# Gate and up matrices of the experts as three one-pass products of high and low parts

## The chip, the cores and the metric

The kernel runs on one core of a Trainium2 chip. The metric is the device time of one execution in microseconds (us). Before the change it is 1403.93 us, the median of 3 runs (1400.19 to 1405.15).

## What is computed

The reference is a two-layer encoder on 512 tokens of width 1024, all float32. Layer 0 mixes with attention, layer 1 with a convolution module; each layer then has a mixture of 16 experts, of which every token uses two. The experts are what the change touches:

```python
def moe(x, w_router, router_bias, w_gate, w_up, w_down):
    ...
    for e in range(N_EXPERTS):                              # 16
        hid = jax.nn.silu(xt @ w_gate[e]) * (xt @ w_up[e])  # 512x1024 @ 1024x512
        y = y + gates[:, e:e + 1] * (hid @ w_down[e])       # 512x512 @ 512x1024
    return y.reshape(b, s, d)
```

## The kernel before

The kernel computes an expert only for the tokens that were routed to it. GpSimd gathers up to 128 token rows of 4 KB from DRAM (an indirect DMA, L1770), TensorE turns them into feature order (rows_T, L807), ScalarE and VectorE copy one half each to SBUF (rows_copy), and TensorE multiplies them with the gate and the up matrix (gate_up, L810): 8 float32 matmuls of 128x512 each, and each float32 matmul stands in the trace as two records. SiLU (ScalarE, L1119) and the product (hidden, VectorE, L1493) give 128x512 hidden values, TensorE transposes them (hidden_T, L825) and multiplies them with the down matrix (down, L828). GpSimd then scatters the 128x1024 result to the array Y in DRAM (L1783).

The down matrix is already multiplied in another form. ScalarE copies it into a tile of a one-pass type (down_hi, the high part, L980 called from hidden_copy), VectorE subtracts that from the matrix and writes what is left, the low part, over the matrix in its ring slot (low_parts, L1503), and the hidden values are split in the same way (L1125 and L1498). The product is then three one-pass matmuls: high by high, high by low, low by high.

The matrices arrive through a ring of 6 slots of 2 MB. SyncE issues the load of chunk c when TensorE has finished chunk c-6 (L548 to 557). TensorE takes the work of an expert e in the order gate_up(e), rows_T(e+1), down(e-1), hidden_T(e). ScalarE, VectorE and GpSimd each have their own queue written out by hand and wait on counted semaphores. GpSimd's queue is, expert by expert:

```python
for e in (2, 3):
    gather(e + 2, i * 2 + (e + 2), i)
    scatter(e, i * 2 + e, i)
```

So the gather for expert e+1 stands in this queue right behind the scatter of expert e-2, and that scatter waits until both halves of the result of down(e-2) are copied out of PSUM (rows_out: ScalarE L1138, VectorE L1509). Ahead of each of the two DMAs GpSimd copies one column of row numbers (L1760), an SBUF to SBUF copy of 128x1.

## Time and profile before

| | |
|---|---|
| median of 3 runs | 1403.93 us |
| span of the profiled execution | 1403.2 us |
| TensorE busy | 1252.2 us (89%) |
| VectorE busy | 641.5 us (46%) |
| ScalarE busy | 377.8 us (27%) |
| GpSimd busy | 173.0 us (12%) |
| DMA, mean over the span | 200 GB/s, 280.65 MB |

The profile counts the span from the first to the last instruction; nothing else of the profiled execution is given, and the median of the runs is 0.7 us above its span. Two stretches, from about 345 to 691 us and from about 1009 to 1360 us, are the experts of the two layers, half of the whole span. A line with "<-" names what an engine waited for. "arena" and "ring" are the SBUF tensors in which most tiles lie; "ps" is PSUM.

### The profile page before, as it was taken

Reading aid. Unit: us, or ns where it says so; the run is one execution under the profiler, and the core shown is the slowest. Engines: PE = TensorE matmul, PEld = TensorE weight load, DVE = VectorE, ACT = ScalarE, POOL = GpSimd, SP = SyncE. Lnnn points to the kernel's source line nnn. Section 1 sums busy time; section 2 is a strip of 40 time slices with the busy share of each in tenths; the row PEclk is TensorE's granted clock in tenths of the full one; section 3 lists DMA queues with packets and bytes.
Section 4 is the critical chain, followed back from the end, with each engine's and each line's share of the span. In section 5 each row is a group of like instructions: output and inputs, shape, how many; then the busy total and the mean of one; then the engine's idle time right before and its main releaser. Section 6 shows DMA issues by size and latency. Waiting matters only on the chain.

```text
span 1403.2 us, 12585 instructions
## 1 busy us (share of the span) xinstructions
PE 1252.2 (89%) x4421; PEld 745.6 (53%) x4421; DVE 641.5 (46%) x1024; ACT 377.8 (27%) x603; POOL 173.0 (12%) x198
## 2 busy tenths in 40 slices
PE   6999999995999999999619999889599999999960
PEld 5799766553466556556314444335445555655540
DVE  5222145443542333334283999944444333333327
ACT  4221155312232332233142111130213223223312
POOL 3000000001010111111071000000101111111104
PEclk9999999996999999999858999989699999999985
DMA  9653410214488988999830110201459898899613
GB/s 266 218 187 120 183 58 1 90 43 175 176 323 334 335 322 333 337 339 310 296 139 30 60 60 11 110 0 53 165 184 323 319 332 321 325 340 331 252 41 156
DMA packets 60161, 280.65 MB, mean 200 GB/s; under 512 B 8593, under 2 KB 11329, under 8 KB 51748
## 3 DMA queue, kind: packets, MB, share of 16 engines
q1 hardware_dynamic: 42864, 234.89, 46.3%
q0 software_dynamic: 13696, 31.32, 6.6%
q10 hardware_dynamic: 3556, 13.87, 2.8%
q8 instruction: 26, 0.43, 0.1%
q14 instruction: 19, 0.15, 0.0%
HBM read 273.52 MB, written 28.02 MB: 215 GB/s over the span
## 4 chain that ended last, share of the span: by engine, by line
PE 74%; DVE 16%; DMA 6%; issue 2%; ACT 1%; POOL 0%; POOLq 0%; SPq 0%; ACTq 0%; DVEq 0%
PE ps L595 68%; DVE arena L1683 8%; DMA arena<-xs,arena 4%; PE ps L807 2%; PE ps L698 2%; DVE x_tok L1631 1%; PE ps L825 1%; DVE x_tok L1634 1%; DMA Y<-arena 1%; DVE mv L1623 1%; DMA arena<-Y 1%; DMA arena<-in_x_dram 1%; PE ps L604 1%; DVE stats L1347 0%; DVE stats L1348 0%
## 5 line engine op out<-in xcount | busy, mean ns | idle before, releaser
L595 PE MATMUL ps<-ring,arena 128*128 128x512 f32 x1152 | 507.8, 600 | 8.1 <-ACT arena L1248 6.5
L595 PEld LDWEIGHTS ps<-ring,arena 128*128 128x128 f32 x1152 | 219.0, 193 | 273.2 <-issue 271.6
L980 ACT ACTIVATE arena<-ps 128x512 f32<-128x512 f32 (+3 forms) x73 | 42.5, 585 | 408.2 <-PE ps L807 231.9
L1503 DVE TENSOR_TENSOR ring_part<-ring,down_hi 128x1024 fp32r<-128x1024 f32 x128 | 148.6, 1220 | 8.1 <-ACT down_hi L980 8.1
L1493 DVE TENSOR_TENSOR arena<-ps,arena 128x512 f32<-128x512 f32 x32 | 22.1, 691 | 228.1 <-issue 151.9
L980 ACT ACTIVATE down_hi<-ring 128x1024 fp32r<-128x1024 f32 x128 | 124.3, 1046 | 0.0
L1683 DVE SCALAR_TENSOR_TENSOR arena<-arena 128x512 f32<-128x512 f32 x181 | 121.1, 745 | 0.0
L595 PE MATMUL ps<-x_feat,ring 128*128 128x512 f32 x256 | 114.0, 605 | 0.3 <-issue 0.3
L595 PE MATMUL ps<-down_hi,hidT_hi 128*128 128x512 f32 x256 | 105.1, 410 | 6.0 <-DVE ring_part L1503 6.0
L595 PE MATMUL ps<-down_hi,hidT_lo 128*128 128x512 f32 x256 | 101.9, 398 | 0.0
L595 PE MATMUL ps<-ring_part,hidT_hi 128*128 128x512 f32 x256 | 101.7, 397 | 0.0
L1783 POOL DMA_INDIRECT Y<-arena x32 | 33.4, 1045 | 529.0 <-DVE arena L1509 495.2
L1509 DVE COPY arena<-ps 128x512 f32<-128x512 f32 x32 | 22.1, 690 | 153.1 <-PE ps L595 153.1
L595 PE MATMUL ps<-arena 128*128 128x4 bf16 (+5 forms) x358 | 85.6, 376 | 4.2 <-DVE arena L1437 3.9
L595 PEld LDWEIGHTS ps<-x_feat,ring 128*128 128x128 f32 x256 | 49.7, 194 | 63.0 <-issue 62.5
L595 PE MATMUL ps<-x_hi,ring_part 128*128 128x512 f32 x288 | 71.7, 403 | 3.0 <-DVE ring_part L1282 3.0
L595 PEld LDWEIGHTS ps<-x_hi,ring_part 128*128 128x128 f32 x288 | 56.2, 196 | 15.8 <-issue 3.8
L595 PEld LDWEIGHTS ps<-arena 64*128 64x128 f32 (+2 forms) x358 | 41.4, 155 | 42.9 <-issue 37.5
L595 PEld LDWEIGHTS ps<-down_hi,hidT_hi 128*128 128x128 f32 x256 | 49.3, 193 | 16.3 <-issue 6.9
L1282 DVE TENSOR_TENSOR ring_part<-ring,ring_part 128x1024 fp32r<-128x1024 f32 x24 | 29.1, 1221 | 62.5 <-ACT ring_part L980 62.4
L595 PE MATMUL ps<-ring,x_feat 128*128 128x512 f32 x128 | 55.6, 594 | 0.4 <-ACT x_feat L980 0.4
L595 PEld LDWEIGHTS ps<-down_hi,hidT_lo 128*128 128x128 f32 x256 | 49.2, 192 | 10.8
(189 smaller groups left out, 1239.8 us busy)
## 6 DMA issues: line engine op xcount, KB each, us to landing
ring<-in_w_gate_dram SPq DMA_DIRECT2D x32, 2048.0 KB, 9.4
ring<-in_w_up_dram SPq DMA_DIRECT2D x32, 2048.0 KB, 8.8
ring<-in_w_down_dram SPq DMA_DIRECT2D x32, 2048.0 KB, 9.3
ring<-in_w_pw_dram SPq DMA_DIRECT2D x6, 2048.0 KB, 10.4
ring<-in_w_in_attn_dram SPq DMA_DIRECT2D x5, 2048.0 KB, 13.7
arena<-Y ACTq DMA_DIRECT2D x16, 512.0 KB, 7.1
bias_rep<-bias_one ACTq DMA_DIRECT2D x1, 4608.0 KB, 18.0
ring<-in_w_out_attn_dram SPq DMA_DIRECT2D x2, 2048.0 KB, 11.0
```

What stands on the lines that cost most here:

```text
L595: return pe.matmul(out_, lhsT, rhs, start=first, stop=last)
L604: ins = pe.transpose(ps[6 + half][:, k * P:(k + 1) * P], x_tok[:, t, 4 * half + k::8], ident[:, :])
L698: ins = pe.transpose(ps[4 + n % 2][:, P * (b - b0):P * (b - b0 + 1)], probs[:, u % 4, P * b:P * (b + 1)], ident[:, :])
L807: ins = pe.transpose(ps[2 + half][:, k * P:(k + 1) * P], xg[:, par, 4 * half + k::8], ident[:, :])
L825: ins = pe.transpose(ps[4][:, k * P:(k + 1) * P], hid[:, k * P:(k + 1) * P], ident[:, :])
L980: return act.activation(out_, in_, ACT.Copy)
L1282: tt(lo, w, hi.bitcast(F32), ALU.subtract).then_inc(S["w_lo"], 1)
L1493: tt(hid, ps[1][:, :], sig, ALU.mult).then_inc(m["hid"], 1)
L1503: tt(slot_part(c, KE)[:, k, :], slot(c, KE)[:, k, :], down_hi[:, k, :].bitcast(F32), ALU.subtract).then_inc(m["dn_lo"], 1)
L1509: dve.tensor_copy(y_sb[:, e % 2, 512:1024], ps[6][:, :]).then_inc(m["y_cpV"], 1)
L1683: ins = stt(sums[j % 2], u[:, j:j + SEQ], taps[:, c, j:j + 1], sums[j % 2], ALU.mult, ALU.add)
L1783: pool.indirect_dma_start(out=Y[l], out_offset=bass.IndirectOffsetOnAxis(ap=curs[:, 2 + par:3 + par], axis=0), in_=y_sb[:, par, :], in_off ...
```

## The change

The gate and the up matrix are multiplied as the down matrix is. ScalarE makes the high part of each half matrix (weight_high), VectorE the low part in place (weight_low), and so it is with the gathered rows (rows_high, rows_low); gate_up has three one-pass matmuls for each float32 one. The high parts lie in turn in two buffers of one matrix each, so the high half h of chunk p waits for TensorE to finish half h of chunk p-2. The rows in feature order have one buffer for the high and one for the low part where there were two whole buffers. Both halves of an expert's result are now copied out of PSUM by ScalarE, and in its queue they stand behind the high parts of the next up matrix and of the hidden values. At the start of each layer's experts VectorE's routing work is interleaved with low parts.

```diff
-        xgT = at(32, 2 * D).rearrange("p (b k n) -> p b k n", b=2, k=KD)
+        xgT = at(32, D).rearrange("p (k n) -> p k n", k=KD)
+        xgT_hi = one_pass_at("xgT_hi", arena_base + 32 * 1024, D).rearrange("p (k n) -> p k n", k=KD)
+        xgT_lo = one_pass_at("xgT_lo", arena_base + 36 * 1024, D).rearrange("p (k n) -> p k n", k=KD)
...
-        down_hi = one_pass_at("down_hi", arena_base, 4096).rearrange("p (k n) -> p k n", k=KE)
+        HALF = CH // 2
+        even_hi = x_hi.rearrange("p k n -> p (k n)")
+        odd_hi = one_pass_at("odd_hi", arena_base, CH)
+        first_up_hi = [one_pass_at(f"first_up_hi{h}", arena_base + kib * 1024, HALF) for h, kib in enumerate((63, 40))]
+        def hi_half(p, h):
+            if p == 1:
+                return first_up_hi[h]
+            return (odd_hi if p % 2 else even_hi)[:, HALF * h:HALF * (h + 1)]
...
-                            if which == 2:
-                                m.wait(sp, "dn_mm", 2 * (n - 2) + 2, i, 4)
-                            else:
-                                m.wait(sp, "gu_mm", 2 * (n - 1) + which + 1, i, 4)
+                            m.wait(sp, "w_mm", 2 * (c - base - SLOTS + 1), i, 12)
...
-                    c = base + (3 * e - 1 if e else 0)
-                    for half in range(2):
-                        filled(pe, c + half, i)
-                        for k in range(KD):
-                            ins = mm(ps[half][:, :], xgT[:, e % 2, k, :], slot(c + half)[:, k, :], k == 0, k == KD - 1)
-                        ins.then_inc(m["gu_mm"], 1)
+                    for half, p in enumerate((gate_at(e), up_at(e))):
+                        w_lo = slot_part(base + p)
+                        for h in range(2):
+                            m.wait(pe, "e_lo", 2 * p + h + 1, i, 12)
+                            w_hi = hi_half(p, h).rearrange("p (k n) -> p k n", k=4)
+                            for k in range(4 * h, 4 * h + 4):
+                                mm(ps[half][:, :], xgT_hi[:, k, :], w_hi[:, k - 4 * h, :], k == 0, False)
+                                mm(ps[half][:, :], xgT_hi[:, k, :], w_lo[:, k, :], False, False)
+                                ins = mm(ps[half][:, :], xgT_lo[:, k, :], w_hi[:, k - 4 * h, :], False, k == KD - 1)
+                            ins.then_inc(m["w_mm"], 1)
...
-                    for k in range(KE):
-                        m.wait(pe, "dn_hi", KE * e + k + 1, i, 2 * KE)
-                        m.wait(pe, "dn_lo", KE * e + k + 1, i, 2 * KE)
-                        for half in range(2):
-                            n = slice(half * 512, (half + 1) * 512)
-                            terms = [(hidT_hi, down_hi), (hidT_hi, w_lo), (hidT_lo, down_hi)]
-                            for a, (x_part, w_part) in enumerate(terms):
-                                ins = mm(ps[5 + half][:, :], x_part[:, k, :], w_part[:, k, n],
-                                         k == 0 and a == 0, k == KE - 1 and a == 2)
-                            if k == KE - 1:
-                                ins.then_inc(m["dn_mm"], 1)
+                    p = down_at(e)
+                    w_lo = slot_part(base + p, KE)
+                    for h in range(2):
+                        m.wait(pe, "e_lo", 2 * p + h + 1, i, 12)
+                        w_hi = hi_half(p, h).rearrange("p (k n) -> p k n", k=2)
+                        for k in range(2 * h, 2 * h + 2):
+                            for half in range(2):
+                                n = slice(half * 512, (half + 1) * 512)
+                                mm(ps[5 + half][:, :], hidT_hi[:, k, :], w_hi[:, k - 2 * h, n], k == 0, False)
+                                mm(ps[5 + half][:, :], hidT_hi[:, k, :], w_lo[:, k, n], False, False)
+                                ins = mm(ps[5 + half][:, :], hidT_lo[:, k, :], w_hi[:, k - 2 * h, n], False, k == KE - 1)
+                        ins.then_inc(m["w_mm"], 1)
...
+                def rows_high(e, i=None):
+                    for half in range(2):
+                        m.wait(act, "xt_mm", 2 * e + half + 1, i, 4)
+                        copy(xgT_hi[:, 4 * half:4 * half + 4, :], ps[2 + half][:, :].rearrange("p (k n) -> p k n", k=4))\
+                            .then_inc(m["xt_hi"], 1)
+                def weight_high(p, h, i=None):
+                    if h == 0:
+                        filled(act, base + p, i)
+                    if p == 3:
+                        m.wait(act, "idx_mm", len(STAGES))
+                    elif p >= 2:
+                        m.wait(act, "w_mm", 2 * (p - 2) + h + 1, i, 12)
+                    copy(hi_half(p, h), slot(base + p, 1)[:, 0, HALF * h:HALF * (h + 1)]).then_inc(m["e_hi"], 1)
...
-                    copy(y_sb[:, e % 2, 0:512], ps[5][:, :]).then_inc(m["y_cpA"], 1)
+                    for half in range(2):
+                        copy(y_sb[:, e % 2, 512 * half:512 * (half + 1)], ps[5 + half][:, :]).then_inc(m["y_cp"], 1)
+                def expert(e, i=None):
+                    if e >= 2:
+                        rows_out(e - 2, i)
+                    for h in range(2):
+                        weight_high(down_at(e - 1), h, i)
+                    silu(e, i)
+                    for h in range(2):
+                        weight_high(gate_at(e + 1), h, i)
+                    rows_high(e + 1, i)
+                    for h in range(2):
+                        weight_high(up_at(e + 1), h, i)
+                    hidden_high(e, i)
...
-                silu(1)
-                rows_copy(2)
-                rows_out(0)
-                hidden_copy(1)
...
+                def weight_low(p, h, i=None):
+                    m.wait(dve, "e_hi", 2 * p + h + 1, i, 12)
+                    n = slice(HALF * h, HALF * (h + 1))
+                    tt(slot_part(base + p, 1)[:, 0, n], slot(base + p, 1)[:, 0, n], hi_half(p, h).bitcast(F32),
+                       ALU.subtract).then_inc(m["e_lo"], 1)
...
-                    dve.tensor_copy(y_sb[:, e % 2, 512:1024], ps[6][:, :]).then_inc(m["y_cpV"], 1)
...
+                def expert(e, i=None):
+                    for h in range(2):
+                        weight_low(down_at(e - 1), h, i)
+                    weight_low(gate_at(e + 1), 0, i)
+                    hidden(e, i)
+                    weight_low(gate_at(e + 1), 1, i)
+                    rows_low(e + 1, i)
+                    for h in range(2):
+                        weight_low(up_at(e + 1), h, i)
+                    hidden_low(e, i)
+                for h in range(2):
+                    weight_low(gate_at(0), h)
+                slots(l, 1)
+                rows_low(0)
+                for h in range(2):
+                    weight_low(up_at(0), h)
+                slots(l, 2)
                 rest_of_routing(l)
...
-                rows_copy(1)
-                low_parts(0)
-                hidden(1)
-                rows_copy(2)
-                rows_out(0)
-                low_parts(1)
...
+                for h in range(2):
+                    weight_low(gate_at(1), h)
+                rows_from_slots(l, 1)
+                rows_low(1)
+                hidden_low(0)
+                for h in range(2):
+                    weight_low(up_at(1), h)
+                expert(1)
...
-                    m.wait(pool, "y_cpA", e + 1, i, 2)
-                    m.wait(pool, "y_cpV", e + 1, i, 2)
+                    m.wait(pool, "y_cp", 2 * e + 2, i, 4)
```

ScalarE, one expert at the same place of the loop. Before: SiLU (L1119), rows_copy and rows_out (both arena<-ps), then the hidden values and four quarters of the down matrix.

```order
L1119 ACTIVATE arena<-ps 128x512
L980 ACTIVATE arena<-ps 128x512 x2
L980 ACTIVATE hidT_hi<-ps 128x512
L980 ACTIVATE down_hi<-ring 128x1024 x4
L1119 ACTIVATE arena<-ps 128x512
```

Now, with the loop's branch between two experts (L1135 is SiLU, odd_hi and x_hi are the two buffers of high parts, xgT_hi is the rows, arena<-ps x2 is rows_out):

```order
L986 ACTIVATE hidT_hi<-ps 128x512
L1178 REGISTER_ALU
L1178 COMPARE_AND_BRANCH
L986 ACTIVATE arena<-ps 128x512 x2
L986 ACTIVATE odd_hi<-ring 128x2048 x2
L1135 ACTIVATE arena<-ps 128x512
L986 ACTIVATE x_hi<-ring 128x2048 x2
L986 ACTIVATE xgT_hi<-ps 128x512 x2
L986 ACTIVATE odd_hi<-ring 128x2048 x2
L986 ACTIVATE hidT_hi<-ps 128x512
```

Where rows_out stood ahead of the high parts of one matrix and of the hidden values, it now stands behind the high parts of the up matrix and the hidden values, and there are six high halves of 2048 elements to an expert where there were four pieces of 1024.

VectorE, one expert, before: hidden, rows_copy, rows_out, the low hidden values, the four low pieces of down.

```order
L1493 TENSOR_TENSOR arena<-ps,arena 128x512
L1485 COPY arena<-ps 128x512
L1509 COPY arena<-ps 128x512
L1498 TENSOR_TENSOR hidT_lo<-ps,hidT_hi 128x512
L1503 TENSOR_TENSOR ring_part<-ring,down_hi 128x1024 x4
```

Now:

```order
L1507 TENSOR_TENSOR ring_part<-ring,odd_hi 128x2048 x2
L1507 TENSOR_TENSOR ring_part<-ring,x_hi 128x2048
L1515 TENSOR_TENSOR arena<-ps,arena 128x512
L1507 TENSOR_TENSOR ring_part<-ring,x_hi 128x2048
L1500 TENSOR_TENSOR xgT_lo<-ps,xgT_hi 128x512 x2
L1507 TENSOR_TENSOR ring_part<-ring,odd_hi 128x2048 x2
L1519 TENSOR_TENSOR hidT_lo<-ps,hidT_hi 128x512
```

rows_out (L1509) is gone from VectorE, and the two-input subtractions have grown from 4 pieces of 1024 to 6 of 2048 elements per partition. GpSimd's queue is the same in both kernels.

## Rows read from the trace of the kernel before

**Rows 1.** The chain that ended last: start us, length us, what.

```profile
387.19 0.89 PE ps L807 x8
...
640.40 13.73 PE ps L595 x32
654.14 0.89 PE ps L807 x8
...
1051.56 0.88 PE ps L807 x8
...
1321.41 0.89 PE ps L807 x8
```

**Rows 2.** Stretches by time: length, busy by engine, PEclk, DMA share, GB/s.

```profile
408.63:429.16 20.53, 20.53 (x69) 11.86 (x69) 7.40 (x8) 6.09 (x9) 3.74 (x4) 1.00 0.90 333
```

**Rows 3.** The chain through one late gather of the second layer.

```profile
1113.28 1.16 PE ps L807 x8
...
1119.95 0.70 DVE arena L1509
...
1121.51 0.18 POOL Y L1783
...
1122.53 0.71 POOL arena L1760
...
1124.20 9.94 DMA arena<-xs,arena
...
1135.34 5.49 PE ps L595 x24
```

**Rows 4.** Groups by form: line engine op, tiles, shape, count, busy us, mean ns.

```profile
L1503 DVE TENSOR_TENSOR ring_part<-ring,down_hi 128x1024 fp32r<-128x1024 f32 x128 | 148.6, 1220 | 8.1 <-ACT down_hi L980 8.1
L980 ACT ACTIVATE down_hi<-ring 128x1024 fp32r<-128x1024 f32 x128 | 124.3, 1046 | 0.0
...
L980 ACT ACTIVATE arena<-ps 128x512 f32<-128x512 f32 x66 | 39.3, 597 | 401.5 <-PE ps L807 231.9 <-PE ps L595 163.8 <-PE ps L666 5.7
...
L1498 DVE TENSOR_TENSOR hidT_lo<-ps,hidT_hi 128x512 fp32r<-128x512 f32 x32 | 22.1, 691 | 11.8 <-ACT hidT_hi L980 11.8
```

**Rows 5.** Gathers (L1770), issue to landing: layer 1, layer 2, one with idle DMA engines.

```profile
DMA to landing us min/median/max: 5.9/6.4/8.2
DMA to landing us min/median/max: 6.1/9.1/11.0
DMA to landing us min/median/max: 4.2/4.2/4.2
```

**Rows 6.** Issues of SyncE in the second layer: start us, us, what.

```profile
1119.94 0.38 SPq L556 DMA_DIRECT2D ring<-in_w_down_dram  x1
1127.42 0.33 SPq L556 DMA_DIRECT2D ring<-in_w_gate_dram  x1
```

**Rows 7.** GpSimd and VectorE side by side: start us, us, what.

```profile
347.68 0.20 POOL L1760 COPY arena<-arena 128x1 int32<-128x1 int32 x1
...
642.59 0.70 POOL L1760 COPY arena<-arena 128x1 int32 x1
...
642.02 1.23 DVE L1503 TENSOR_TENSOR ring_part<-ring,down_hi 128x1024 fp32r<-128x1024 f32 x1 [0.25 <-ACT down_hi L980]
...
643.16 1.22 DVE L1503 TENSOR_TENSOR ring_part<-ring,down_hi 128x1024 fp32r<-128x1024 f32 x1
```

**Rows 8.** TensorE at the end of the first layer's experts.

```profile
679.99 0.60 PE L825 MATMUL ps<-ident,arena 128*128 128x128 f32 x4
683.59 0.47 PE L595 MATMUL ps<-down_hi,hidT_hi 128*128 128x512 f32 x1 [3.00 <-DVE ring_part L1503]
```

**Rows 9.** The stretch after it, in the columns of rows 2.

```profile
684.00:690.00 6.00, 6.00 (x21) 4.75 (x20) 2.84 (x3) 1.00 (x2) 0.00 (x0) 0.72 0.98 374
```

**Rows 10.** VectorE at the start of the first layer's experts.

```profile
352.81 0.69 DVE L1485 COPY arena<-ps 128x512 f32<-128x512 f32 x1 [7.51 <-PE ps L807]
353.42 7.68 DVE L1437 TENSOR_TENSOR arena<-slot_bf,arena 128x3584 bf16<-128x3584 bf16 x2
```

More of the change, by code:

```diff
@@ L475, in item_views, with gate_at, up_at, down_at @@
             return tiles_of({"q": qT, "k": kT, "vT": vgT}[kind][:, what, :], pair), in_tiles(bank, pair)
[L477 to L478 removed]
+        def gate_at(e):
+            return 3 * e - 1 if e else 0
+        def up_at(e):
+            return 3 * e if e else 1
+        def down_at(e):
+            return 47 if e == 15 else 3 * e + 4
         ITEM_END = {c: max(n for n, it in enumerate(ITEMS) if it[2] == c) + 1 for c in range(6)}
@@ L1447, in rest_of_routing @@
                 m = L[l]
-                slots(l, 1)
-                slots(l, 2)
                 link(tt(mtmp, m0, scores_s, ALU.mult))
@@ L1499, in low_parts @@
                         .then_inc(m["ht_lo"], 1)
-                    c = down_chunk(l, e)
-                    for k in range(KE):
-                        m.wait(dve, "dn_hi", KE * e + k + 1, i, 2 * KE)
-                        tt(slot_part(c, KE)[:, k, :], slot(c, KE)[:, k, :], down_hi[:, k, :].bitcast(F32), ALU.subtract).then_inc(m["dn_lo"], 1)
-                def rows_out(e, i=None):
-                    m.wait(dve, "dn_mm", 2 * e + 2, i, 4)
-                    if e >= 2:
-                        m.wait(dve, f"s_done{e % 2}", 16 * (e // 2), i, 16)
-                    dve.tensor_copy(y_sb[:, e % 2, 512:1024], ps[6][:, :]).then_inc(m["y_cpV"], 1)
@@ L1511, in experts @@
-                rows_copy(0)
+                def expert(e, i=None):
[5 more added lines that the diff above has]
+                    rows_low(e + 1, i)
+                    for h in range(2):
+                        weight_low(up_at(e + 1), h, i)
+                    hidden_low(e, i)
+                for h in range(2):
+                    weight_low(gate_at(0), h)
@@ L1512, in experts @@
+                slots(l, 1)
+                rows_low(0)
+                for h in range(2):
+                    weight_low(up_at(0), h)
+                slots(l, 2)
                 rest_of_routing(l)
                 hidden(0)
-                rows_copy(1)
-                low_parts(0)
-                hidden(1)
-                rows_copy(2)
-                rows_out(0)
-                low_parts(1)
-                hidden(2)
-                rows_copy(3)
-                rows_out(1)
-                low_parts(2)
@@ L1525, in experts @@
-                with dve.Fori(0, ROUNDS - 1) as i:
-                    for e in (3, 4):
-                        hidden(e, i)
-                        rows_copy(e + 1, i)
-                        rows_out(e - 1, i)
-                        low_parts(e, i)
-                for e in (13, 14):
-                    hidden(e)
-                    rows_copy(e + 1)
-                    rows_out(e - 1)
-                    low_parts(e)
+                for h in range(2):
+                    weight_low(gate_at(1), h)
@@ L1536, in experts @@
+                rows_from_slots(l, 1)
+                rows_low(1)
+                hidden_low(0)
+                for h in range(2):
+                    weight_low(up_at(1), h)
+                expert(1)
+                with dve.Fori(0, ROUNDS) as i:
+                    for e in (2, 3):
+                        expert(e, i)
+                expert(14)
+                for h in range(2):
+                    weight_low(down_at(14), h)
                 hidden(15)
-                rows_out(14)
@@ L1538, in experts @@
-                low_parts(15)
-                rows_out(15)
+                for h in range(2):
+                    weight_low(down_at(15), h)
+                hidden_low(15)
             def more_tiles(l):
@@ L1600, in more_tiles @@
                         for half in range(2):
-                            last = dve.tensor_copy(xgT[:, 0, 4 * half:4 * half + 4, :],
+                            last = dve.tensor_copy(xgT[:, 4 * half:4 * half + 4, :],
                                                    ps[2 + half][:, :].rearrange("p (k n) -> p k n", k=4))
```

109 lines of the change are left out of this document (38 added, 71 removed).

## The prediction

> **What bounds the kernel now.** I read the page's forty slices first: TensorE is full in both expert stretches and the DMA engines nearly so. The chain that ended last then gives the cadence. rows_T(2) begins at 387.19 us and rows_T(15) at 654.14, thirteen experts later: 266.95 us; in the second layer it is 1051.56 to 1321.41, 269.85 us [rows 1]. Together 536.8 us for 26 periods, 20.65 each. Inside a clean period the engine never rests: 20.53 of 20.53 us busy, against 7.40 for VectorE and 6.09 for ScalarE, with the DMA engines at 0.90 and 333 GB/s [rows 2]. The largest piece is gate and up, 32 records in 13.73 us [rows 1]; down is 24 one-pass matmuls in 5.49 us, 0.229 each [rows 3].
>
> One chain lies close behind. In the second layer some periods end on the DMA of a gather. From rows_T at 1113.28: down follows and ends 6.65 us later, VectorE has the result copied at +7.37, the scatter is issued at +8.23, GpSimd's column copy begins at +9.25, the gather is issued at +10.92 and lands 9.94 us later, at +20.86, and the next rows_T was waiting for it [rows 3]. In the first layer the median gather took 6.4 us, so it landed at about +17.3, some 3 us before it was wanted [rows 5].
>
> **What the change removes.** Gate and up become 48 one-pass matmuls: 48 x 0.229 = 10.98 us for 13.73, that is 2.75 us less per expert. If TensorE stayed the bound the period would be 20.53 - 2.75 = 17.8 us.
>
> **What it adds on ScalarE and VectorE.** Neither 2048-wide operation is in the trace. ScalarE's copy of 1024 is 1.046 us, of 512 from PSUM 0.597 [rows 4]: by the slope 1.94 us for 2048, at most 2 x 1.046 = 2.09. VectorE's subtraction is 1.220 for 1024 and 0.691 for 512: 2.28 by the slope, at most 2.44. Per expert ScalarE then has 6 x 1.94 + 6 x 0.597 (two of rows, two of the result, SiLU, hidden) = 15.2 us, VectorE 6 x 2.28 + 4 x 0.69 = 16.4 us. Both fit into 17.8 us, VectorE with 1.4 to spare.
>
> **What it moves, the term that decides.** rows_out leaves VectorE and goes behind weight_high(up) and hidden_high in ScalarE's queue. Counted from the start of rows_T: down ends at +6.65 as now. The second high half of the up matrix waits for just that (chunk p-2 is this down matrix), so it runs from +6.7 to +8.6. hidden_high follows to +9.2, the two result copies to +10.3 (pieces on one engine overlap by 0.05 to 0.1). The result is ready at +10.3 instead of +7.37, 2.95 us later. GpSimd's queue is unchanged, so scatter, column copy and gather follow: gather issued at +13.9, against +10.92. Behind the gather waits rows_T, and behind that TensorE's whole queue, down included, which starts the next turn of the same loop. So the period is 13.9 + landing, if that exceeds 17.8: it does from a landing of 3.9 us on, and even a gather with idle DMA engines took 4.2 [rows 5]. The wait on the gather takes TensorE's place as the bound in every period.
>
> How long is a landing then? Known: 5.9 to 8.2, median 6.4, in layer 1; 6.1 to 11.0, median 9.1, in layer 2; 4.2 on idle engines [rows 5]. What shares the engines is the weight traffic. SyncE loads the down slot at +6.7 and the gate slot at +14.1 of this period [rows 6]; a gather issued at +10.9 sends most rows before the gate load. Now the gate slot comes free after half of 10.98: +7.1 + 5.5 = +12.6, ahead of the gather at +13.9, so the gather competes with the gate load from its first row, and the up load follows. Against that stands that longer periods leave the engines more idle time. I take 8.0 us, between the two medians, and keep 6 and 11 for the range. Period: 13.9 + 8.0 = 21.9 us.
>
> Two smaller terms come on top. First, GpSimd's column copy takes 0.20 us alone and took 0.70 from 642.59, when VectorE was in a subtraction from 642.02 to about 643.2: it ended just after that [rows 7]. Ahead of the gather the copy now starts at about +12.2, and VectorE begins the low half of the next down matrix at +12.2 too (its high half follows rows_out on ScalarE, 1.94 us). If VectorE is first the copy waits up to 2.3 us, if not nothing: I take 0.4, with 0 and 2.3 as ends. The Trainium skill (SBUF — State Buffer, "Who interferes with whom") has it that a VectorE instruction with two SBUF inputs and a GpSimd instruction that reads SBUF exclude each other for the whole instruction; the row agrees, and by that rule the wait scales with the longer pieces.
>
> Second, the clock. After a rest of 3.00 us TensorE's granted clock fell: 0.72 on average over 684 to 690 us [rows 8, 9], that is some 3.4 us at the lower of its levels, 1.7 us lost. The new rest is 21.9 - 17.8 = 4 us per expert, so the loss may come in every period, and it falls on down, which is on the loop. I take 0.5 us, the ends are 0 and 1.7. In sum 22.8 us a period.
>
> **Start and end of the stretches.** At the start VectorE's first two low halves (4.6 us) lie in its wait of 7.51 us for rows_T; one slots piece of 3.84 comes before rows_low instead of after the copy [rows 10], which makes gate_up(0) about 1.7 us late; gate_up(0) and gate_up(1) save 5.5, and about 2.3 of that goes to low parts ahead of gate_up(1): -1.5 us. At the end gate_up(15) saves 2.75; the rest of 3.00 us before down(15) becomes about 1.5, as its low parts are done in advance and only hidden_high and hidden_low remain; with that the clock's 1.7 us are kept; the second result copy on ScalarE costs 0.5. Some -6 us. For two layers -15 us. Nothing else in the program is touched.
>
> **Sum.** 26 x 22.8 = 592.8, less 536.8: +56.0; less 15: +41. On the profiled execution's span of 1403.2 that is 1444.2, and with the 0.7 us by which the median lies above it 1445 us. The point from which the sign turns is a period of 20.65 + 15/26 = 21.2 us, an effective landing of 7.3 us with all additions: not far off.
>
> **The rivals.** (a) The gathers stay as quick as in layer 1: 13.9 + 6.4 = 20.3 us, without loss by lock or clock (a rest of 2.5 us). 26 x 20.3 - 536.8 - 15 = -24: 1380 us, faster. For it: periods as long as now mean DMA load as now. Against it: half the gathers of layer 2 were slower under the same load. (b) The loop does not bind, as ScalarE gets to the result earlier than I lay out or the landing is far shorter; then TensorE's 17.8 us hold, or the DMA engines: 333 GB/s x 20.53 us is 6.84 MB an expert, and at the 374 GB/s of the busiest stretch [rows 9] 18.3 us. 26 x 17.8 or 18.3 gives 1315 to 1328 us. For it: busy sums alone allow it. Against it: the queue orders. The Trainium skill (SBUF — State Buffer, "A bandwidth-pool intuition that's wrong") gives about 358 GB/s from HBM for one core; at that rate the period would be 19.1 us and the time about 1349, though this trace shows 374. I give that 3 in 100 within (b). (c) Everything adds up: landing 10.5, copy blocked 1, clock 1.0, 26.4 us a period; 1403.9 + 26 x 5.75 - 15 = 1538; halfway to it lies 1490. For it: landings of 11.0 us are in the trace with less traffic beside them [rows 5]; against: TensorE's rest thins out the weight loads. (d) The change does not do what it says, TensorE not gaining its 2.75 us: then the gather loop still sets the period, and only start and end lose their six savings of 2.75 us: 1461.
>
> **Chances.** Forecast 0.54, (a) 0.20, (b) 0.12, (c) 0.10, (d) 0.04. What can be told from no change here is 0.5%, 7 us: periods of 20.9 to 21.5. Part of the forecast's lower side lies there and below. Faster 0.29, same 0.07, slower 0.64. The likeliest case's own range is 1400 to 1490; since (a) has the other sign, the range goes from 1368 to 1495, leaving out (b) and the worst of (c).
>
> **What would show it.** In the profile after: TensorE's share of busy time falls, rows_T has an idle time of 2.5 to 5 us before it, released by the gather's DMA, in 13 periods of each layer; gate and up show 48 records of 0.23 us pitch; ScalarE's second result copy ends about 3.6 us after down; the gather's median landing is 7 to 9 us; GpSimd's column copy sometimes takes 2 us. It is wrong if rows_T(3) to rows_T(15) follow each other without rest (then (b)), if the rest stands before gate_up or down and is released by VectorE, or if landings are at 6.4 us (then (a)).

## The result: 12.5% slower, outside the range

| | before | after |
|---|---|---|
| median of the runs beside each other | 1402.06 us (4 runs) | 1576.61 us (4 runs, 1569.60 to 1585.11) |
| ratio, with its 95% interval | | 1.1248 (1.1191 to 1.1305) |
| span of the profiled execution | 1403.2 us | 1567.2 us |
| mean granted TensorE clock | 0.936 | 0.875 |

The forecast was 1445 us with a range up to 1495. The direction was right, the size was not: the loss is 175 us instead of 41, and even the worst rival, (c) with 1538 us, lies below it.

The page of the changed kernel, first the busy time and instructions of each engine, then TensorE, its granted clock and the DMA engines in forty slices, then the chain that ended last by engine, then the costliest groups that matter here (busy us, mean ns of one, idle time before them and what ended it):

```profile
span 1567.2 us, 13863 instructions
PE 1220.2 (78%) x4933; PEld 883.1 (56%) x4933; DVE 923.3 (59%) x1088; ACT 643.8 (41%) x731; POOL 309.9 (20%) x198
...
PE   7999999957777777677719999796777687767770
...
PEclk9999999968897978888959999897788899888895
DMA  9734302044685756748840202004376767675704
...
PE 49%; DMA 19%; DVE 15%; issue 7%; POOL 5%; ACT 4%; POOLq 1%; ACTq 0%; SPq 0%; DVEq 0%
...
L1507 DVE TENSOR_TENSOR ring_part<-ring,x_hi 128x2048 fp32r<-128x2048 f32 x96 | 219.5, 2290 | 86.8 <-ACT x_hi L986 86.7
L986 ACT ACTIVATE x_hi<-ring 128x2048 fp32r<-128x2048 f32 x96 | 183.7, 1918 | 96.2 <-PE ps L602 96.2
L813 PE MATMUL ps<-ident,arena 128*128 128x128 f32 x256 | 56.4, 391 | 205.6 <-DMA arena<-xs,arena 205.6
L1781 POOL COPY arena<-arena 128x1 int32 (+1 forms) x64 | 125.0, 1953 | 67.8 <-DVE arena L1491 67.7
```

TensorE is no longer full in the two expert stretches, its clock falls there, and the DMA engines, nearly full before, stand at 0.4 to 0.8. The row of L813 says where the time went: TensorE stood idle ahead of rows_T for 205.6 us, all of it behind a gather's DMA. The chain gives 19% to DMA.

Period by period it is the same. rows_T(2) starts at 391.96 us and rows_T(15) at 745.51; in the second layer it is 1139.42 to 1491.03. That is 705.2 us for 26 periods, 27.12 each, against 20.65 [rows 1]: +168.4 us. All the rest of the program together is 4.4 us shorter. One stretch from rows_T(3) to rows_T(15), in the columns of [rows 2] (TensorE, weight load, VectorE, ScalarE, GpSimd, clock, DMA share, GB/s):

```profile
419.09:745.51 326.42, 244.42 (x1008) 199.68 (x1009) 194.96 (x120) 174.31 (x144) 93.54 (x48) 0.84 0.65 247
```

Per period of these twelve TensorE works 20.4 us of 27.2, VectorE 16.2, ScalarE 14.5; the clock is 0.84 and the DMA engines move 247 GB/s. No engine is full: this is a loop of waits. One turn of it, as the chain of waits of the changed kernel shows it (start, us, what; the rows left out are issue times of queues):

```profile
487.39 12.64 DMA arena<-xs,arena
...
500.07 1.97 PE ps L813 x8
502.05 7.46 PE ps L602 x24
...
511.36 0.57 ACT hidT_hi L986
511.93 0.98 ACT arena L986 x2
...
513.78 1.02 POOL Y L1803
...
514.80 2.29 POOL arena L1781
...
517.92 8.90 DMA arena<-xs,arena
...
526.87 1.33 PE ps L813 x5
```

The reader is to hold this against [rows 3], the same chain before. rows_T 1.97 us instead of 1.16, down 7.46 instead of 5.49, the result copied at +12.8 from the start of rows_T instead of +7.4, the column copy 2.29 instead of 0.71, the gather issued at +17.85 instead of +10.92, and its landing 8.9 us later. The loop is the one that was forecast, but nearly every link is longer than in the forecast.

### The profile page after: what moved, and what is told of

Same layout as the page of the kernel before. It is cut to its first block, busy times and chain, and to the rows that moved or that the text cites. A ratio compares the mean times of both kernels' runs of the same rounds, so it can differ in the third digit from the quotient of the medians.

```text
span 1567.2 us, 13863 instructions
## 1 busy us (share of the span) xinstructions
PE 1220.2 (78%) x4933; PEld 883.1 (56%) x4933; DVE 923.3 (59%) x1088; ACT 643.8 (41%) x731; POOL 309.9 (20%) x198
## 4 chain that ended last, share of the span: by engine, by line
PE 49%; DMA 19%; DVE 15%; issue 7%; POOL 5%; ACT 4%; POOLq 1%; ACTq 0%; SPq 0%; DVEq 0%
PE ps L602 43%; DMA arena<-xs,arena 17%; DVE arena L1704 7%; POOL arena L1781 4%; PE ps L813 3%; ACT arena L986 2%; PE ps L705 1%; ACT hidT_hi L986 1%; DVE x_tok L1652 1%; DVE x_tok L1655 1%; DMA Y<-arena 1%; DVE mv L1644 1%; POOL Y L1803 1%; DMA arena<-Y 1%; DVE ring_part L1507 1%
## 5 line engine op out<-in xcount | busy, mean ns | idle before, releaser
L1507 DVE TENSOR_TENSOR ring_part<-ring,x_hi 128x2048 fp32r<-128x2048 f32 x96 | 219.5, 2290 | 86.8 <-ACT x_hi L986 86.7
L1507 DVE TENSOR_TENSOR ring_part<-ring,odd_hi 128x2048 fp32r<-128x2048 f32 x92 | 210.4, 2290 | 84.9 <-ACT odd_hi L986 84.9
L986 ACT ACTIVATE x_hi<-ring 128x2048 fp32r<-128x2048 f32 x96 | 183.7, 1918 | 96.2 <-PE ps L602 96.2
L813 PE MATMUL ps<-ident,arena 128*128 128x128 f32 x256 | 56.4, 391 | 205.6 <-DMA arena<-xs,arena 205.6
L986 ACT ACTIVATE odd_hi<-ring 128x2048 fp32r<-128x2048 f32 x92 | 176.4, 1920 | 85.1 <-PE ps L602 85.1
L602 PE MATMUL ps<-ring_part,xgT_hi 128*128 128x512 f32 x512 | 202.2, 395 | 0.0
L813 PEld LDWEIGHTS ps<-ident,arena 128*128 128x128 f32 x256 | 45.5, 213 | 216.8 <-DMA arena<-xs,arena 216.7
L1781 POOL COPY arena<-arena 128x1 int32 (+1 forms) x64 | 125.0, 1953 | 67.8 <-DVE arena L1491 67.7
L602 PE MATMUL ps<-x_hi,xgT_hi 128*128 128x512 f32 x256 | 105.0, 410 | 12.5 <-DVE xgT_lo L1500 12.5
L602 PEld LDWEIGHTS ps<-ring_part,xgT_hi 128*128 128x128 f32 x512 | 98.4, 192 | 19.9
L602 PE MATMUL ps<-x_hi,xgT_lo 128*128 128x512 f32 x256 | 102.8, 402 | 0.0
L602 PE MATMUL ps<-odd_hi,xgT_hi 128*128 128x512 f32 x240 | 94.9, 395 | 0.0
```

The costliest lines, as they stand in the source:

```text
L602: return pe.matmul(out_, lhsT, rhs, start=first, stop=last)
L813: ins = pe.transpose(ps[2 + half][:, k * P:(k + 1) * P], xg[:, par, 4 * half + k::8], ident[:, :])
L986: return act.activation(out_, in_, ACT.Copy)
L1507: tt(slot_part(base + p, 1)[:, 0, n], slot(base + p, 1)[:, 0, n], hi_half(p, h).bitcast(F32), ALU.subtract).then_inc(m["e_lo"], 1)
L1781: chain(pool.tensor_copy(dst, tab[:, e:e + 1] if isinstance(e, int) else tab[:, bass.ds(e, 1)]))
```

## The experiments

Two numbers make up a period here: the offset, from the start of rows_T to the issue of the gather, and the landing, from there to the last row. All experiments are read by them, as means over the same 26 periods, worked out from the starts and landings in each trace.

| kernel | time us | span us | period | offset | landing |
|---|---|---|---|---|---|
| before | 1402 | 1403.2 | 20.65 | 10.83 | 7.6 |
| after | 1576.6 | 1567.2 | 27.12 | 17.06 | 10.0 |
| e1 result first | 1549.5 | 1547.4 | 26.15 | 14.89 | 11.2 |
| e3 pieces of 1024 | 1520.5 | 1518.0 | 25.38 | 15.46 | 9.9 |
| e6 up load held | 1520.8 | 1518.7 | 25.01 | 16.82 | 8.2 |
| e10 e1 with e6 | 1491.2 | 1489.0 | 23.93 | 14.35 | 9.5 |
| e9 28 idle matmuls | 1560.4 | 1558.1 | 26.78 | 15.84 | 10.4 |
| e4 56 idle matmuls | 1649.2 | 1646.9 | 30.22 | 14.99 | 9.7 |
| b3 kernel before, result late | 1549.3 | 1547.3 | 25.76 | 18.47 | 7.3 |
| e2 gather first | 1325.9 | 1323.6 | 17.73 | off the path | 11.7 |
| e11 e2 with e3 | 1318.5 | 1320.1 | 17.73 | off the path | 11.1 |
| b1 kernel before, gather first | 1398.3 | 1399.3 | 20.53 | off the path | 6.8 |

e1, e3, e4, e6, e9, e10 and b3 have one execution each, so I compare their spans with the changed kernel's 1567.2 us, trace against trace. That execution is the quickest of its four, whose spans lie between 1567.2 and 1582.8 us, so some 15 us between single executions mean nothing here; the period, the offset and the landing tell more than the total.

**Is it the gather's loop at all?** In e2_gather_first GpSimd issues each gather one expert earlier, ahead of the scatter that waits for the result. Nothing else changes.

```diff
+                gather(2, 2)
                 for e in (0, 1):
-                    gather(e + 2, e + 2)
+                    gather(e + 3, e + 3)
                     scatter(e, e)
...
-                with pool.Fori(0, ROUNDS) as i:
+                with pool.Fori(0, ROUNDS - 1) as i:
...
                     for e in (2, 3):
-                        gather(e + 2, i * 2 + (e + 2), i)
+                        gather(e + 3, i * 2 + (e + 3), i)
                         scatter(e, i * 2 + e, i)
```

> The changed kernel with one edit on GpSimd: each gather stands one place earlier in its queue, ahead of the scatter that it stood behind, so it is issued a period before its rows are wanted. Theory: TensorE's rest before rows_T is gone, the period falls from 27.1 us to TensorE's 17.8 or what the DMA engines allow, 18.3 to 19.1: 1320 to 1360 us. Rival (the other engines or the weight loads cannot keep up): the period stays above 21 us and the time above 1420, with TensorE then waiting before gate_up or down for VectorE's low parts.

Measured: 1325.9 us (4 runs), 0.9463 (0.9438 to 0.9489) of the kernel before on the same chip. Twelve periods of e2, in the columns above, and the landings of eleven gathers in it:

```profile
406.86:619.62 212.76, 212.76 (x1010) 177.66 (x1008) 192.64 (x121) 171.78 (x144) 91.05 (x47) 1.00 0.99 382
...
DMA to landing us min/median/max: 10.1/12.4/12.7
```

TensorE is busy for 212.76 of 212.76 us, 17.73 a period, at full clock. The landings are longer than in the changed kernel, and they cost nothing, since each has a whole expert's time to spare. So the whole loss of 175 us, and 75 us more, hung on the place of one DMA in one queue. The theory that a later result delays the gather stands; the rival that VectorE, ScalarE or the DMA engines limit the new form falls.

The same edit in the kernel before is b1_gather_first, to keep the gain of the gather's place apart from that of the one-pass form.

> The kernel before, with each gather one place earlier in GpSimd's queue, ahead of the scatter it stood behind. Theory (in the kernel before, the gather had some 3 us to spare in the first layer and bound some periods of the second): the five or six long periods of layer 2 fall to 20.53 us, in all 3 to 4 us: 1397 against 1401; the float32 form keeps its period of 20.53. Rival (what the reordered queue gained in the changed kernel is a gain of its own): 1380 or less.

Measured: 1398.3 us (10 runs), ratio 0.9972 (0.9956 to 0.9987). The kernel before had almost nothing to win there. From b1 to e2 the form alone gives 26 x (20.53 - 17.73) = 73 us; the two medians lie 72 us apart.

**Does a late result alone do it?** b3_result_late goes the other way: the kernel before, all matmuls as they were, with both result copies put behind the parts of the down matrix on ScalarE and VectorE.

```diff
                         rows_copy(e + 1, i)
-                        rows_out(e - 1, i)
                         hidden_copy(e, i)
+                        rows_out(e - 1, i)
...
                     rows_copy(e + 1, i)
-                    rows_out(e - 1, i)
                     low_parts(e, i)
+                    rows_out(e - 1, i)
```

> The kernel before, its matmuls and splits untouched, with one edit: on ScalarE and on VectorE the copy of an expert's result stands behind the high and low parts of the next down matrix instead of ahead of them. Theory (what costs is where the result copy stands, as the gather hangs on it): result ready about 6 us later, gather issued at +17 instead of +10.9 us after rows_T, landing 7 to 9, rest and clock on top: period 25 to 27 us, time 1510 to 1560, slower than before by 8 to 11% with no matmul changed. Rival (the loss needs the new matmuls and splits): 1400 to 1420.

Measured: 1549.3 us, 10.5% over the kernel before. A turn of its chain of waits:

```profile
491.82 1.27 PE ps L807 x8
493.09 6.96 PE ps L595 x24
...
506.72 0.61 DVE arena L1509
...
508.20 1.02 POOL Y L1783
...
509.22 0.21 POOL arena L1760
...
510.27 7.38 DMA arena<-xs,arena
...
517.69 0.47 PE ps L807
```

With no change to any product the period grows to 25.8 us by the place of the result copies. Two more things can be read off: the column copy takes 0.21 us here, where VectorE has nothing to do, and down takes 6.96 us behind a rest, where it took 5.49 without one [rows 3].

**How much is the place of the result?** e1_result_first moves the result copies of the changed kernel ahead of the second high half of the up matrix, the one that waits for down to end.

```diff
-                    if e >= 2:
-                        rows_out(e - 2, i)
...
-                    for h in range(2):
-                        weight_high(up_at(e + 1), h, i)
+                    weight_high(up_at(e + 1), 0, i)
+                    rows_out(e - 1, i)
+                    weight_high(up_at(e + 1), 1, i)
                     hidden_high(e, i)
```

> The changed kernel with one edit on ScalarE: the copies of an expert's result out of PSUM stand ahead of the second high half of the up matrix and of the high hidden values instead of behind them. Theory (the loop rows_T, down, result, scatter, gather, rows_T sets the period of 27.1 us): the result is ready 2.5 us earlier, so is the gather, and 26 periods shorten by 2.5 us each: about 1505 us, more if the gather then also overtakes the weight load. Rival (VectorE, ScalarE or the DMA bandwidth cannot keep up with the period anyway): within 10 us of the changed kernel's 1577.

Measured: 1549.5 us, a span 20 us below that of the changed kernel; about 1505 was expected. The offset fell by 2.17 us as it should, but the landing rose by 1.2 us: in both layers the median gather now took 11.4 to 11.6 us. Half of the gain was given back in the DMA engines. That was the first sign that the landing depends on when in the period the gather is issued.

**VectorE's long instructions.** e3_pieces makes each low half in two subtractions of 1024 instead of one of 2048.

```diff
-                    tt(slot_part(base + p, 1)[:, 0, n], slot(base + p, 1)[:, 0, n], hi_half(p, h).bitcast(F32),
-                       ALU.subtract).then_inc(m["e_lo"], 1)
+                    for a in range(2):
+                        n = slice(HALF * h + 1024 * a, HALF * h + 1024 * (a + 1))
+                        ins = tt(slot_part(base + p, 1)[:, 0, n], slot(base + p, 1)[:, 0, n],
+                                 hi_half(p, h)[:, 1024 * a:1024 * (a + 1)].bitcast(F32), ALU.subtract)
+                    ins.then_inc(m["e_lo"], 1)
```

> The changed kernel with VectorE's subtractions of 2048 elements each issued as two of 1024. Theory (GpSimd's column copy and its building of the gather wait for the VectorE instruction that is running): the column copy falls from 2.28 us to about 1.2, the gather instruction from 2.67 to about 1.6, the period by 2 us, the time to about 1520. Rival (GpSimd is slow for another reason, such as the loop's instructions): both durations stay and the time is within 10 us of 1577.

Measured: 1520.5 us, as expected. First what GpSimd does before and at a gather in the changed kernel (start, us, the operation, and in brackets its idle time before), with VectorE beside it:

```profile
513.77 1.02 POOL L1803 DMA_INDIRECT Y<-arena  x1 [21.86 <-ACT arena L986]
514.80 2.28 POOL L1781 COPY arena<-arena 128x1 int32 x1
517.92 2.70 POOL L1791 DMA_INDIRECT arena<-xs,arena  x1 [0.85 <-POOL arena L1781]
...
514.74 2.29 DVE L1507 TENSOR_TENSOR ring_part<-ring,odd_hi 128x2048 fp32r<-128x2048 f32 x1 [0.36 <-ACT odd_hi L986]
517.41 2.29 DVE L1507 TENSOR_TENSOR ring_part<-ring,odd_hi 128x2048 fp32r<-128x2048 f32 x1 [0.38 <-ACT odd_hi L986]
```

and then GpSimd in e3:

```profile
504.56 1.02 POOL L1805 DMA_INDIRECT Y<-arena  x1 [22.90 <-ACT arena L986]
505.58 1.20 POOL L1783 COPY arena<-arena 128x1 int32 x1
507.64 1.16 POOL L1793 DMA_INDIRECT arena<-xs,arena  x1 [0.85 <-POOL arena L1783]
```

In the changed kernel VectorE starts a subtraction at 514.74, GpSimd's column copy starts at 514.80, and both end together at 517.03 and 517.08. With half the length the copy takes 1.20 us; in b3, beside an idle VectorE, 0.21. The Trainium skill (SBUF — State Buffer, "Who interferes with whom") has it that a VectorE instruction with two SBUF inputs keeps a GpSimd instruction that reads SBUF out until it ends; that agrees with the copy's 0.21, 1.20 and 2.28 us.

The gather's own instruction goes from 2.70 to 1.16 us in the same way; in b3 it took 1.04. It too reads SBUF, since its 128 row numbers lie there (arena in "arena<-xs,arena"). In the changed kernel the subtraction that is running when it starts ends 1.78 us later, at 519.70, and the instruction 0.92 us after that; in e3 the running one ends 0.25 us after its start, and the instruction 0.91 us after that. What comes after this wait is not held up by the next subtraction. In e1 VectorE and the gather's instruction run like this:

```profile
510.74 4.48 DVE L1505 TENSOR_TENSOR ring_part<-ring,odd_hi 128x2048 fp32r<-128x2048 f32 x2
```

```profile
511.11 2.82 POOL L1789 DMA_INDIRECT arena<-xs,arena  x1 [0.85 <-POOL arena L1779]
```

The first of the two subtractions ends at 513.02 and the second follows without a pause until 515.22, yet the gather's instruction ends at 513.93, again 0.91 us after the first. The same section infers that such a subtraction does not hold up GpSimd's writing of DMA descriptors, the entries that tell the DMA engines what to move; these rows agree, if the wait is for the row numbers and the 0.91 us are the writing, which no run takes apart.

The offset fell by 1.6 us. The mean landing hardly did (10.0 to 9.9), although the instruction at its start is 1.5 us shorter.

**The rest and the clock.** e4_filler puts 56 small matmuls whose product nobody reads ahead of each rows_T from the third on, to take TensorE's rest away; e9_filler28 puts 28.

```diff
                     par = e % 2
+                    if e >= 3:
+                        for _ in range(56):
+                            mm(ps[7][:, 128:256], ident[:, :], ident[:, :])
                     m.wait(pe, f"g_full{par}", 16 * (e // 2 + 1), i, 16)
```

> The changed kernel with 56 matmuls of 128x128 on the identity matrix (some 6 us of added work, whose result nothing reads) ahead of each rows_T from expert 3 on, in TensorE's rest. Theory (the rest lowers the granted clock and slows rows_T and down, which lie on the loop): rows_T falls from 1.97 to about 1.1 us, down from 7.1 to about 5.5, the period by 2.4, the time to about 1515 in spite of the added work. Rival (the clock costs nothing on the path): the time stays or grows.

Measured: 1649.2 us, not the 1515 expected. The rows of e4, a long stretch and then TensorE at one rows_T, at the transposes that follow down, and at the filler:

```profile
418.00:780.00 362.00, 362.00 (x2349) 326.90 (x2348) 193.78 (x120) 173.06 (x144) 93.55 (x48) 1.00 0.60 226
...
508.66 1.04 PE L816 MATMUL ps<-ident,arena 128*128 128x128 f32 x8
...
515.02 0.60 PE L837 MATMUL ps<-ident,arena 128*128 128x128 f32 x4
...
526.39 12.66 PE L602 MATMUL ps<-ident 128*128 128x128 f32 x112
```

Each float32 matmul of the filler is two records, 112 in all and 12.66 us; that is more than the rest, and TensorE itself sets the period, 30.2 us. But the clock is 1.00 throughout, and so the trace shows what the links of the loop cost without a rest: rows_T 1.04 us, down has ended 6.36 us after the start of rows_T, and the offset is 14.99 instead of 17.06. The column copy took 2.22 us on the average in both kernels, so this difference is not the copy's. The clock is worth 2.1 us of the offset, on the average.

> The changed kernel with 28 matmuls on the identity matrix ahead of each rows_T from expert 3 on, half of the earlier number, 56 records or about 6.3 us of added work inside a rest of about 9. Theory (the clock is lost to the rest): rows_T 1.0 to 1.2 us for 1.97, down about 5.5 for 7.1, period 24.7 to 25.5, time 1515 to 1540 in spite of the work added. Rival (clock no cost on the path, or any rest of 3 us loses it again): 1577 or more.

Measured: 1560.4 us, 9 us of span less, where 1515 to 1540 was expected. The 9 us are not clear of the 15 us between executions of one kernel. The offset fell by 1.2 us and the landing rose by 0.4. Of the 26 rows_T with filler ahead of them 7 still took 1.9 us or more, where 21 did in the changed kernel, and in 11 periods the filler left no rest at all. It agrees with the clock as a part of the loss and says little more.

**What makes a landing long.** The gather's packets share the DMA engines with the weight loads. e6_hold_up lets SyncE issue the up load only when the gather is in.

```diff
+                            if which == 1:
+                                m.wait(sp, f"g_full{n % 2}", 16 * (n // 2 + 1), i, 16)
                             sp.dma_start(slot(c, KE if which == 2 else KD), expert_w(e, which))\
```

> The changed kernel with one edit on SyncE: in the loop the load of an up matrix also waits until the gather that TensorE rests for has landed. Theory (a gather lands 6.3 to 7.5 us after its issue when its packets leave ahead of the up load and 12 to 13.5 us when they share the DMA engines with it): all landings fall to 6 to 9 us, mean 10.0 to about 7.5, the period from 27.1 to about 24.6, the time to about 1510. Rival (long landings come from the gather itself, its row count or the building of its descriptors): the landings stay spread from 6 to 13 us and the time stays or grows.

Measured: 1520.8 us, near the expected 1510. The landings of the 13 gathers of each layer, in the changed kernel and then in e6:

```profile
DMA to landing us min/median/max: 6.3/8.9/13.5
DMA to landing us min/median/max: 6.0/12.2/13.0
```

```profile
DMA to landing us min/median/max: 6.3/8.7/13.5
DMA to landing us min/median/max: 6.2/8.4/9.2
```

Of the 26 landings in the changed kernel 13 lie at 11.2 to 13.5 us and 13 at 6.0 to 9.7; in e6 the mean falls from 10.0 to 8.2. The edit holds back the loads inside the loop alone, so one gather of each layer still has an up load issued 2.9 us behind it: these two took 13.5 us, the maximum above, and 6.2 us. The other 24 lie at 6.2 to 9.2. So the long landings need the up load beside them, and not every gather beside one is slow. SyncE's loads around a slow gather (issued at 487.39, landed after 12.6 us) and around a quick one (issued at 712.78, landed after 6.3 us) in the changed kernel:

```profile
485.06 0.33 SPq L563 DMA_DIRECT2D ring<-in_w_gate_dram  x1
490.33 0.33 SPq L563 DMA_DIRECT2D ring<-in_w_up_dram  x1
...
710.28 0.34 SPq L518 DMA_DIRECT2D ring<-in_w_gate_dram  x1
715.72 0.34 SPq L518 DMA_DIRECT2D ring<-in_w_up_dram  x1
```

In both the gate load is issued 2.3 to 2.5 us before the gather and the up load 2.9 us after it. What differs is when the gate load itself lands: 7.0 to 8.6 us after the issue of the gather beside 11 of the 13 slow ones (7.75 beside the one shown), 4.9 to 5.9 us beside the quick ones (5.10). In e6 it goes the same way, with the gate load in at 5.0 to 5.5 us beside the gathers of 6.2 to 6.7, and at 6.2 to 8.2 beside the longer ones. Where the gate load is late the gather is late with it, and the up load then adds to that; why the gate load is late in about half of the periods stays open.

e10_first_hold joins e6 and e1.

> The up load held back as in the kernel before this one, and the result copies of ScalarE ahead of the second high half of the up matrix, which alone brought 28 us of the 65 expected while the mean landing grew from 10.0 to 11.3 us. Theory (the missing part went into gathers that came to lie beside the up load): with the load held back the order on ScalarE brings its full 2.5 us per period, some 60 us below the kernel with the held load alone, about 1450. Rival (the order on ScalarE brings only 1.1 us per period for a reason on ScalarE or GpSimd): about 1480.

Measured: 1491.2 us where 1450 was expected; the rival said 1480. SyncE's down and gate load and GpSimd's gather in e10:

```profile
492.32 0.38 SPq L565 DMA_DIRECT2D ring<-in_w_down_dram  x1
498.25 0.34 SPq L565 DMA_DIRECT2D ring<-in_w_gate_dram  x1
...
498.37 2.82 POOL L1791 DMA_INDIRECT arena<-xs,arena  x1 [0.85 <-POOL arena L1781]
```

and in e6:

```profile
503.93 0.34 SPq L565 DMA_DIRECT2D ring<-in_w_gate_dram  x1
...
506.25 2.69 POOL L1793 DMA_INDIRECT arena<-xs,arena  x1 [0.85 <-POOL arena L1783]
```

The gather comes 2.5 us earlier in the period, as in e1, and thus only 0.12 us after the gate load instead of 2.3 us. Its landing grows from 8.2 to 9.5 us. It also meets the tail of the load before: the down load, issued 6.05 us ahead of it, landed 2.7 us after its issue, while in e6 the load before the last was in by then, in all periods but one. So the earlier gather has the end of one load and the whole of the next beside it, and about half of what was won goes again. Both fit the rows; no run held the gate or the down load back, so how much each does is not shown.

**The best version.** e11_gf_pieces is e2 with the short subtractions of e3.

> The changed kernel with the gather one place earlier in GpSimd's queue and VectorE's subtractions in pieces of 1024. Theory (GpSimd's waits for VectorE are off the path in the loop once the gather is early, and on it only for the first gather of a layer, whose column copy took 2.1 us): 17.7 us a period still, 1 us less at each layer's start: 1323 to 1326, the same as 1325.9 within 0.3%. Rival (they still cost in the loop, or 24 pieces cost VectorE its slack): 1315 or less, or 1335 or more.

Measured: 1318.5 us (6 runs, 1316.45 to 1321.91), 0.9402 (0.9375 to 0.9430) of the kernel before; 1323 to 1326 was expected. The period is 17.73 as in e2. The traces differ outside the loop: from rows_T(15) of layer 1 to rows_T(0) of layer 2 it takes 356.8 us instead of 359.3, and rows_T(2) of layer 1 comes 0.6 us earlier. That is 3.1 of the 3.5 us by which the two spans differ; the medians differ by 7 us, but the traced execution of e11 is the longest of its six, and e2 and e11 did not run beside each other. e12_gf_pieces_first adds the order of e1 to it.

> The same with the result copies ahead of the second high half of the up matrix on ScalarE. Theory: the result is off the path in the loop, and the later high half has 3 us to spare, so no change in the period; at the end the last result but one is copied earlier: 1322 to 1326. Rival (the up matrix's low half comes too late for TensorE): period above 18.5 us, 1345 or more.

Measured: 1321.1 us (6 runs), 0.9420 (0.9393 to 0.9447), no gain over e11. Once the gather is off the path, where the result stands does not matter.

## Why the prediction was wrong in size, step by step

- **Gate and up, 10.98 us.** Right. With a TensorE that never rests the period is 17.73 us (17.8 in the prediction).
- **ScalarE and VectorE.** Right. Copies of 2048 take 1.92 us (1.94), subtractions 2.29 (2.28), and a period has 14.5 and 16.2 us of work (15.2 and 16.4). Neither bounds: e2 runs at TensorE's period.
- **The loop.** Right. The moved result copies delay scatter, column copy and gather; rows_T waits for the gather in every period of the loops, and b3 shows the same loop without the new products.
- **The rest before rows_T**, expected at 2.5 to 5 us, was 10.7 us at most and some 7.4 on average (81.9 us in 11 rests, the last rows of this section). That follows from the terms that come next.
- **Landing, taken as 8.0 us: 10.0.** This is the first failed step. The prediction saw that the gather would meet the gate load and that the up load would follow, and yet took a value between two medians of before, because TensorE's rest would thin out the loads. The traffic is thinner on the average (247 GB/s against 333 [rows 2]), but not where the gather lies: in 24 of the 26 periods it stands right between the gate and the up load. e6 gives back 1.9 us of it.
- **The clock, taken as 0.5 us: 2.1.** The second failed step. The prediction had its price in [rows 9], 1.7 us, as the upper end, and took less than a third of it, with no row to choose that value by. In the chain of the changed kernel above, rows_T and down together take 2.8 us more than before. e4 measures 2.1 on the average.
- **The column copy held up, taken as 0.4 us: 1.6.** The third. The prediction saw that VectorE's low half and the copy begin at the same time (+12.2 both) and priced it as if VectorE would seldom be first. It was first each time. Both count from the end of the result copies (512.91 in the chain above): VectorE's subtraction starts 1.83 us later, behind one high half on ScalarE, and the column copy 1.89 us later, behind the scatter. In all 26 periods the copy took 1.90 to 2.29 us; what is new in it, against the 0.63 us of the kernel before, is 1.6. The held-up start of the gather's own instruction, which the prediction did not see, lies inside the landing; without it, in e3, the landing was 9.9 us all the same.
- **The result ready at +10.3.** Counted without the clock, some 0.5 us pessimistic: 13.9 + 1.6 would be 15.5, and e4 shows 14.99.
- **Sum.** Offset 17.06 for 14.8, landing 10.0 for 8.0: 27.1 for 22.8 us a period, 26 x 4.3 = 112 us. **Start and end** gave 4.4 us instead of 15. Some 6 of these 11 us come from the start of the two stretches, where TensorE now rests 9.8 and 9.6 us ahead of rows_T(0) and rested 6.7 and 6.8 us before: GpSimd's first column copy and its first gather stood behind VectorE's subtractions there too, which the prediction did not count (the row below, GpSimd in the changed kernel, for 0.20 us before [rows 7]). With the short subtractions of e11 that rest is 7.4 and 7.2 us. The other 5 us are not located. 112 + 11 = 123 us is the difference of the traced span to the 1444 forecast for it; another 9 lie between this execution and the median.

```profile
346.67 2.10 POOL L1781 COPY arena<-arena 128x1 int32<-128x1 int32 x1 [12.43 <-DVE arena L1491]
```

The rest of the fourth point is read from the waits of the changed kernel between 400 and 700 us (us in total, times, longest):

```profile
PEld ps L813 <- DMA arena<-xs,arena: 86.5, 11, 11.1
PE ps L813 <- DMA arena<-xs,arena: 81.9, 11, 10.7
```

The common fault is in how the three terms were sized. Each had its upper end in the text (11, 1.7 and 2.3 us); the clock and the copy were taken near the lower one, the landing in the middle, and rival (c), "everything adds up", got 0.10. The clock's term does hang on the others: a longer offset or landing makes the rest longer, and without a rest (e4) the clock cost nothing. The copy and the landing do not hang on the clock: in e4, at full clock, the copy still took 2.22 us and the landing 9.7. That all three came out near or above their values in (c) is shown; that they drive each other is shown for the clock alone. Measured against (c): landing 10.0 of 10.5, copy 1.6 of 1.0, clock 2.1 of 1.0.

Rival (b) was right about what the new form can do (1315 to 1328 us; e2 and e11 measured 1325.9 and 1318.5), and wrong that this kernel does it. Against (a) speak the landings, against (d) the full 2.8 us that e2 gains over b1. In e2 the DMA engines moved 382 GB/s over 213 us, reads and writes together. The Trainium skill (SBUF — State Buffer, "A bandwidth-pool intuition that's wrong") gives about 358 GB/s from HBM for one core, half of what it gives for a stack of memory that two cores share; by that the prediction had 19.1 us a period. The measured 17.73, with one core running, decides against it as a bound here.

## What to carry to other kernels

When an operation is moved in one queue, follow what hangs on it through the other engines' in-order queues: the costly thing here was not the moved copy but a prefetch that stood behind the scatter waiting for it. Give a prefetch its own place ahead of the wait, far enough that its landing does not matter; shortening the path to it instead gave half the gain back to the weight loads in e1 and e10, though not in e3. And once a forecast says that a loop of waits takes over, add up every link of it, each at the price of the neighbour that it meets there: the load beside the gather, the subtraction beside the copy, the clock after the rest.

## What the runs showed of the hardware

A gather's landing depends on the loads beside it: 4.2 us on idle engines [rows 5], 6.2 to 9.2 where no up load was issued behind it in e6, 6.0 to 13.5 where one followed 2.9 us after it in the changed kernel. The instruction that issues an indirect DMA, not only a copy, waits for a VectorE subtraction with two SBUF inputs that is running when it starts (2.70 against 1.04 us), and is not held up by the next one. Behind a rest that comes back every period TensorE's clock cost 2.1 us a period, more than the 1.7 us worked out from the single rest of 3.00 us in the kernel before.
